# A part of y in PSUM, and another order of both mixers' lists

## What was changed

`y_out` multiplied the carried part of y (PSUM) by the decay and wrote the product to SBUF (`yoe`); it now writes it back to its own PSUM bank, and `y_add` reads it there, so the bank is released by the add. `y_out_s` does the same with the samples' product, and their sum too goes to PSUM, where the multiplication by silu(z) reads it; before, the bank was released before the sum. No operation is added or dropped.

The helpers of the four engines that took a whole unit are split to one part of it for each call, and `y_state` (the samples' C times their state) is parted from `own_state` (the samples' B times x). The lists of both mixers are then written anew, apart for each mixer, with index names `nx` (the unit after), `un`, `u1`, `u2`. In the second mixer C times the carried state (`y_before`), its product and its sum come in the step of `y_sum` (before: one step later), two projections of the next unit are drawn ahead, and projections and decays stand one by one between the other calls. In the first mixer conv comes at the head of the next step. The lists of ScalarE and GpSimd, not shown, are parted and reordered in the same manner (silu of the conv in the order 0, 2, 1, 3; loads of samples' states one at a time between their uses). Waits are added where the new order calls for them.

The diff, cut to the functions of the PSUM change, TensorE's two lists and VectorE's list of the second mixer:

```diff
...
 
-    def y_before(un):
+    def y_before(un, pr):
         u = un.u
         xc = k.xc[un.i % 2]
-        for pr in range(2):
-            p = k.take(pe, ('yo', u, pr), k.narrow)
-            pe.wait_ge(act_done, ('ST16', u))
-            for c in range(4):
-                cs = slice(c * 128, (c + 1) * 128)
-                i = mm(p[:, cs], k.ST16[:, c, pr * 128:(pr + 1) * 128], xc[:, 3, cs])
-            i.then_inc(mm_done.up(('yo', u, pr)), 1)
+        p = k.take(pe, ('yo', u, pr), k.narrow)
+        pe.wait_ge(act_done, ('ST16', u))
+        pe.wait_ge(act_done, ('xc', u, 3))
+        for c in range(4):
+            cs = slice(c * 128, (c + 1) * 128)
+            i = mm(p[:, cs], k.ST16[:, c, pr * 128:(pr + 1) * 128], xc[:, 3, cs])
+        i.then_inc(mm_done.up(('yo', u, pr)), 1)
...
+        pe.wait_ge(act_done, ('xc', u))
         for b in range(4):
             t = 8 * (4 * q + b)
             for pr in range(2):
                 i = mm(p[:, 256 + pr * 128 + t:256 + pr * 128 + t + 8], k.S16[q % 2][:, b, pr * 128:(pr + 1) * 128], k.xcs[un.g % 2][:, 3, t:t + 8])
         i.then_inc(mm_done.up(('yo', un.g, q), ('y', u)), 1)
+
+    def own_state(un, q):
+        u = un.u
         pe.wait_ge(pool_done, ('Bm', un.g, q))
         pe.wait_ge(dve_done, ('xw', u))
         for b in (0, 2):
...
+        if sb.first:
+            for i in range(0, len(units) + 3):
+                nx, un, u1, u2, u3 = near(units, i)
+                if u1:
+                    conv(u1)
+                if u2:
+                    y_sum(u2)
+                if i == 1:
+                    decay(u1, (0, 1, 2, 3))
+                if i == 17 and sb.first:
+                    pool_v(sb, 3, k.dense)
+                if u2:
+                    y_before(u2, 0)
+                if u1 and u1.i:
+                    decay(u1, (3,))
+                if un:
+                    proj(un, (0,))
+                    proj(un, (2,))
+                if u1 and u1.i:
+                    decay(u1, (2,))
+                if u1:
+                    turn_x(u1)
+                    turn_b(u1)
+                if u2:
+                    y_before(u2, 1)
+                if un:
+                    proj(un, (3,))
+                if i == 1:
+                    dt_turn(sb, sb.parts[1])
+                if u1:
+                    turn_cb(u1)
+                if un:
+                    proj(un, (1,))
+                if un and un.i:
+                    decay(un, (0,))
+                if u1:
+                    states(u1, 0)
+                    states(u1, 2)
+                if i == 17 and sb.first:
+                    pool_v(sb, 2, k.dense)
+                if u2:
+                    group_norm(u2, k.narrow)
+                if un:
+                    proj(un, (4,))
+                    proj(un, (5,))
+                if un and un.i:
+                    decay(un, (1,))
+                if i == 0:
+                    dt_sum(sb, sb.parts[1])
+                    dt_turn(sb, sb.parts[0])
+        else:
+            for i in range(-1, len(units) + 3):
+                nx, un, u1, u2, u3 = near(units, i)
+                sx, s0, s1, s2, s3, s4 = [x.smp if x else None for x in near(units, i) + near(units, i - 4)[1:2]]
+                if un:
+                    proj(un, (3,))
+                if u1:
+                    turn_b(u1)
+                if s1:
+                    turn_s(s1)
+                if un:
+                    proj(un, (2,))
+                if u1:
+                    states(u1, 0)
+                if s0:
+                    proj(s0, (2, 3))
+                if i == 1:
+                    dt_turn(sb, sb.parts[1])
+                if i == 1 and sb.s:
+                    dt_sum(sb, sb.parts[2])
+                if s1:
+                    y_state(s1, 1)
+                    own_state(s1, 0)
+                if s2:
+                    own_state(s2, 2)
+                if u1:
+                    states(u1, 2)
+                if i == 17 and sb.s:
+                    pool_v(sb, 3, k.dense, (0,))
+                if i == 18:
+                    pool_v(sb, 3, k.narrow, (1,))
+                if u2:
+                    group_norm(u2, k.narrow)
+                if un and un.i:
+                    decay(un, (0,))
+                if s3:
+                    group_norm(s3, k.narrow if i < 18 else (7,))
+                if un:
+                    proj(un, (4,))
+                if un and un.i:
+                    decay(un, (1,))
+                if i == 0:
+                    dt_sum(sb, sb.parts[1])
+                    dt_turn(sb, sb.parts[0])
+                if un:
+                    proj(un, (5,))
+                if s1:
+                    own_state(s1, 1)
+                if s0:
+                    proj(s0, (4, 5))
+                if s1:
+                    y_state(s1, 2)
+                if un and un.i:
+                    decay(un, (2,))
+                if s2:
+                    own_state(s2, 3)
+                if un:
+                    conv(un)
+                if un and un.i:
+                    decay(un, (3,))
+                if s1:
+                    y_sum_s(s1)
+                if u1:
+                    y_sum(u1)
+                if i == 1 and sb.s:
+                    dt_turn(sb, sb.parts[2])
+                if i == 0:
+                    decay(un, (0, 1, 2, 3))
+                if s0:
+                    conv_s(s0)
+                if nx:
+                    proj(nx, (0,))
+                if sx:
+                    proj(sx, (0, 1))
+                if u1:
+                    y_before(u1, 0)
+                if s0:
+                    y_state(s0, 0)
+                if un and sb.s:
+                    decay_pair(un, (0, 1))
+                if u1:
+                    y_before(u1, 1)
+                if nx:
+                    proj(nx, (1,))
+                if s0:
+                    decay_s(s0)
+                if un:
+                    turn_x(un)
+                if s1:
+                    y_state(s1, 3)
+                if un:
+                    turn_cb(un)
...
-    def y_out(un):
+        dve.wait_ge(mm_done, ('y', u, j))
+        e.scalar_tensor_tensor(k.y2[:, j, 0:n], xc[:, j, 0:n], vcol('dskip', 2 * g + j), k.of(('y', u, j))[:, 0:n], ALU.mult, ALU.add).then_inc(
+            dve_done.up(('yd', u, j), ('out', ('y', u, j))), 1)
+
+    def y_out(un, j):
         u, n = un.u, un.n
-        for j in range(2):
-            dve.wait_ge(mm_done, ('yo', u, j))
-            if un.sb.s:
-                dve.wait_ge(act_done, ('epm', u, j))
-            else:
-                dve.wait_ge(k.epm_in, ('epm', u))
-            e.tensor_tensor(k.yoe[:, j, 0:n], k.of(('yo', u, j))[:, 0:n], k.epm[:, j, 0:n], ALU.mult).then_inc(dve_done.up(('yoe', u, j), ('out', ('yo', u, j))), 1)
-
-    def y_add(un):
+        dve.wait_ge(mm_done, ('yo', u, j))
+        if un.sb.s:
+            dve.wait_ge(act_done, ('epm', u, j))
+        else:
+            dve.wait_ge(k.epm_in, ('epm', u))
+        p = k.of(('yo', u, j))
+        e.tensor_tensor(p[:, 0:n], p[:, 0:n], k.epm[:, j, 0:n], ALU.mult).then_inc(dve_done.up(('yoe', u, j)), 1)
+
+    def y_add(un, j):
         u, n = un.u, un.n
-        dve.wait_ge(dve_done, ('yd', u, 1))
-        dve.wait_ge(dve_done, ('yoe', u, 1))
-        for j in range(2):
-            e.tensor_tensor(k.y2[:, j, 0:n], k.y2[:, j, 0:n], k.yoe[:, j, 0:n], ALU.add).then_inc(dve_done.up(('ye', u, j)), 1)
+        dve.wait_ge(dve_done, ('yd', u, j))
+        dve.wait_ge(dve_done, ('yoe', u, j))
+        e.tensor_tensor(k.y2[:, j, 0:n], k.y2[:, j, 0:n], k.of(('yo', u, j))[:, 0:n], ALU.add).then_inc(dve_done.up(('ye', u, j), ('out', ('yo', u, j))), 1)
 
     def y_out_s(un):
         u, g = un.u, un.g
@@ -1332,26 +1482,27 @@
         if g:
             dve.wait_ge(dve_done, ('y_all', (1, g - 1, 2), 1))
         p = k.of(('y', u))
-        e.tensor_tensor(k.epms[:, :], p[:, 256:512], k.epms[:, :], ALU.mult).then_inc(dve_done.up(('yoe', u)), 1)
+        e.tensor_tensor(p[:, 256:512], p[:, 256:512], k.epms[:, :], ALU.mult).then_inc(dve_done.up(('yoe', u)), 1)
         for j in range(2):
             i = e.scalar_tensor_tensor(k.y2s[:, j, :], xc[:, j, :], vcol('dskip', 2 * g + j), p[:, j * 128:(j + 1) * 128], ALU.mult, ALU.add)
-        i.then_inc(dve_done.up(('yd', u), ('out', ('y', u))), 1)
+        i.then_inc(dve_done.up(('yd', u)), 1)
+        dve.wait_ge(dve_done, ('yoe', u))
         dve.wait_ge(dve_done, ('yd', u))
-        e.tensor_tensor(k.y2s[:, :, :], k.y2s[:, :, :], k.epms[:, :].rearrange("p (j t) -> p j t", j=2), ALU.add).then_inc(dve_done.up(('ye', u)), 1)
+        e.tensor_tensor(p[:, 256:512], k.y2s[:, :, :].rearrange("p j t -> p (j t)"), p[:, 256:512], ALU.add).then_inc(dve_done.up(('ye', u)), 1)
         dve.wait_ge(dve_done, ('ye', u))
         dve.wait_ge(act_done, ('sz', u))
```

(128 more changed lines are left out.)

420 lines of the change are left out of this document (291 added, 129 removed).

## What the kernel has to compute

```python
x, B, C = split(silu(conv(u @ w_in)))            # conv over 4 tokens
a_cs = cumsum(dt * A)                            # in a chunk
w_in = (C @ B.T) * exp(where(causal, a_cs[q] - a_cs[s], -inf)) * dt
y_diag = w_in @ x                                # inside the chunk
st = B.T @ ((exp(a_cs[-1] - a_cs) * dt) * x)     # what the chunk adds to the state
h_last, h_prev = scan(h * exp(a_cs[-1]) + st)    # the carried state
y_off = (C @ h_prev) * exp(a_cs)                 # the carried part of y
y = (y_diag + y_off + d_skip * x) * silu(z)
y = rmsnorm(y, per group)
```

## The kernel as it stood

| what | before |
|---|---|
| median of 3 runs | 2359.06 us (2358.93 to 2665.98) |
| the profiled execution, its own time | 2357.53 us |
| span of its slowest core | 2355.9 us (all cores 2344.0 to 2355.9) |
| mean granted TensorE clock, by core | 0.971 to 0.975 |
| TensorE (PE) busy | 2164.9 us, 92% of the span |
| VectorE (DVE), ScalarE (ACT), GpSimd (POOL) busy | 45%, 40%, 26% |
| chain that ended last | PE 75%, DVE 11%, issue 6%, ACT 5% |
| PE busy, from 295 to 590 us (most of the first mixer) | 272.2 of 295 us |
| PE busy, from 1295 to 1767 us (most of the second mixer) | 379.9 of 472 us |

### Profiler output for the unedited kernel

One profiled execution on the slowest core, in us unless ns is written; L12 is line 12 of the kernel. 1 busy time (PEld: TensorE's weight loads), 2 busy tenths in 40 slices (PEclk: granted clock), 3 DMA queues, 4 the chain that ended last, 5 costly groups with the idle time before them and its releaser, 6 DMA issues.

```text
span 2355.9 us, 41548 instructions; the slowest of 8 cores (2344.0 to 2355.9 us)
## 1 busy us (share of the span) xinstructions
PE 2164.9 (92%) x15058; PEld 1078.4 (46%) x15058; DVE 1071.4 (45%) x2060; ACT 947.3 (40%) x1699; POOL 602.8 (26%) x637
## 2 busy tenths in 40 slices
PE   6999889998999999989999878887878999999996
PEld 2444444444444444434554444444444555455543
DVE  2111478888523311263221476777778323422134
ACT  3110479896211211262110467776773311311124
POOL 2000135454100000031000246766672100000003
PEclk9999899999999999999999989999989999999998
DMA  9745535347774437279445416766668674333422
GB/s 156 104 57 75 121 47 87 68 82 105 97 143 74 75 54 108 45 170 197 63 68 76 126 34 151 160 149 152 145 148 166 98 141 74 60 61 51 73 45 81
DMA packets 217879, 234.93 MB, mean 100 GB/s; under 512 B 18224, under 2 KB 179984, under 8 KB 217552
## 3 DMA queue, kind: packets, MB, share of 16 engines
q0 software_dynamic: 174112, 139.78, 42.3%
q1 hardware_dynamic: 43568, 92.48, 12.5%
HBM read 331.73 MB, written 40.28 MB: 158 GB/s over the span
## 4 chain that ended last, share of the span: by engine, by line
PE 75%; DVE 11%; issue 6%; ACT 5%; POOL 1%; DMA 1%; SPq 1%; DVEq 0%; ACTq 0%; POOLq 0%
PE bank L368 74%; DVE sb_arena L1422 2%; DVE sb_arena L1398 2%; DVE sb_xn L1230 1%; ACT sb_arena L1026 1%; DVE sb_arena L1351 1%; DMA sb_arena<-xT 1%; DVE sb_arena L1433 1%; DVE sb_arena L1230 1%; ACT sb_arena L822 1%; DVE sb_S L1422 1%; ACT sb_arena L909 1%; PE bank L491 1%; ACT sb_arena L904 1%; SPq L1945 1%
## 5 line engine op out<-in xcount | busy, mean ns | idle before, releaser
L368 PE MATMUL bank<-sb_xn,sb_wsl 128*128 128x512 bf16 (+1 forms) x5232 | 1023.0, 351 | 31.5 <-DVE sb_arena L1433 17.7
L368 PEld LDWEIGHTS bank<-sb_xn,sb_wsl 128*128 128x128 bf16 x5232 | 472.4, 99 | 538.8 <-issue 68.9
L368 PE MATMUL bank<-sb_arena 128*128 128x512 bf16 (+5 forms) x2888 | 407.4, 290 | 73.5 <-DVE sb_arena L1433 13.2
L368 PE MATMUL bank<-sb_arena,sb_wsl 128*128 128x512 bf16 (+1 forms) x2096 | 405.9, 349 | 1.1 <-DVE sb_arena L1616 0.9
L1240 DVE TENSOR_TENSOR sb_arena<-bank,sb_arena 128x512 bf16<-128x512 f32 (+1 forms) x220 | 134.3, 612 | 480.5 <-PE bank L368 479.9
L843 ACT ACTIVATE sb_arena<-bank 128x512 f32<-128x512 f32 (+1 forms) x220 | 116.8, 533 | 506.6 <-PE bank L368 475.4
L368 PEld LDWEIGHTS bank<-sb_arena 128*128 128x128 bf16 (+2 forms) x2888 | 205.5, 102 | 250.5 <-issue 107.3
L368 PEld LDWEIGHTS bank<-sb_arena,sb_wsl 128*128 128x128 bf16 x2096 | 190.5, 99 | 200.5 <-issue 3.6
L368 PE MATMUL bank<-sb_xn,sb_arena 128*128 128x512 bf16 (+1 forms) x1168 | 226.2, 350 | 1.9 <-DVE sb_xn L1230 1.8
L822 ACT ACTIVATE sb_arena<-sb_arena 128x512 bf16<-128x512 f32 (+1 forms) x200 | 100.2, 556 | 290.7 <-DVE sb_arena L1252 222.2
L1252 DVE SCALAR_TENSOR_TENSOR sb_arena<-bank,sb_arena 128x512 f32<-128x512 f32 (+1 forms) x80 | 48.9, 611 | 244.7 <-PE bank L368 244.7
(11 more groups left out here) (158 smaller groups left out, 1949.0 us busy)
## 6 DMA issues: line engine op xcount, KB each, us to landing
sb_wsl<-w_gu POOLq DMA_DIRECT2D x25, 1024.0 KB, 15.9
sb_wsl<-w_in POOLq DMA_DIRECT2D x20, 1024.0 KB, 13.7
sb_wsl<-w_in POOLq DMA_DIRECT2D x32, 512.0 KB, 15.4
sb_arena<-ssm SPq DMA_DIRECT2D x32, 512.0 KB, 5.2
o_ssm_s<-sb_arena SPq DMA_DIRECT2D x32, 512.0 KB, 4.2
sb_arena<-w_gu POOLq DMA_DIRECT2D x13, 1024.0 KB, 13.9
sb_wsl<-w_d POOLq DMA_DIRECT2D x9, 1024.0 KB, 12.5
hscr<-sb_arena SPq DMA_DIRECT2D x4, 2048.0 KB, 8.1
```

Source lines behind the costliest of these rows:

```text
L368: return e.matmul(out, l, r, start=start, stop=stop)
```

## Measured

Faster: a run takes 3.0% less time than it did.

The changed kernel takes 2290.32 us against 2359.4 us (the kernel before with one more execution than the three above), a ratio of 0.9704 (95% interval 0.9682 to 0.9726): 69 us, or 3.0%, faster.

What follows compares the result with a forecast made beforehand. TensorE was taken to bound both mixers, in the second through waits in a strictly ordered list. Saving 25 us there and 5 us in the first mixer makes 30 us: 2359 less 30 is 2329 us, range 2290 to 2364.

Steps and rivals of the forecast that it cites:

- The write to PSUM moves nothing of note.: Product and sum of y: the product already reads PSUM, operations stay, DVE has room; a bank held one add longer is bearable.
- I take half of each as saved, 25 us.: Second mixer, TensorE's waits for samples' states (30.9 us), silu behind conv (10.0) and y's eviction (9.4): half of 50.3 us saved.
- A new order can save some 5 us there.: First mixer, 295 to 590 us: TensorE idles 23 us, mostly at the two ends; reordering saves some 5 us.
- The clock: Second mixer: should the fuller list also bring its clock to 1.00, the time lies nearer the low end.
- The way to 2375 us: Held banks and one wait ahead of everything cost about 1 us in each of 32 units, more than the gaps return.
- The range: Whole kernel: time between 2290 and 2364 us, around a forecast of 2329 us.

## Review

### Why the prediction was wrong

The time is 69 us lower, and 30 us were forecast. The direction and the place (the second mixer) were right. The size of the main term was wrong, the term for the first mixer came to nothing, and one of the mechanisms was wrong.

**The main cause.** The new lists let the four engines of the second mixer run side by side: TensorE's idle time there fell from 100.7 to 42.5 us, and that stage from 514.9 to 442.2 us, which is 72.7 of the 79.9 us on the core that was read (core 3). In the mean of the eight cores the stage went from 515.3 to 443.7 us, which is the whole gain. But the order alone doesn't get there. With the carried part of y and the samples' sum kept in SBUF the same lists brought the stage only to 481.7 us and the kernel to 2325.0 us; with the sums in PSUM and the old lists nothing was gained (519.1 us, 2360.6 us). Of the 72.7 us, 33.2 come from the order with the sums in SBUF, and 39.5 from PSUM once that order stands.

**"The write to PSUM moves nothing of note."** The prediction put the other part of the change, the product and the sum of y in PSUM instead of SBUF, at nothing. This step failed in kind. It looked at what the operations take in the old trace, where the sum of two SBUF inputs takes 689 ns, no longer than the product that reads PSUM (682 ns). It missed that GpSimd stood idle until the first of a unit's two sums was done: 73.8 us in the old trace, the largest of all waits for another engine there. As soon as the order ends that wait, GpSimd's work comes beside the sum, and a sum with both inputs in SBUF lasts until GpSimd's running operations have ended: 1435 ns for the prompt's, 2251 ns for the samples' (687 and 429 ns from PSUM). Those that ran beside GpSimd ended 0.55 to 0.56 us (the prompt's, in 24 of 25 cases) and 0.28 to 0.29 us (the samples', in all 8) behind one of its operations, and those without such an operation beside them kept 691 to 693 ns. That is 38.5 us of VectorE time, and the stage was 39.5 us longer; in that kernel the granted clock of the steady part was 0.94 and not 1.00, and the clock's share of the 39.5 us is not parted from the sums'. With the samples' sum alone put back to SBUF, 17 us of longer sums went with 14.3 us more in the time.

**"I take half of each as saved, 25 us."** This is the term that was mis-sized. It took half of TensorE's three longest waits in the second mixer, for the eviction of the samples' states, for silu behind the conv and for the eviction of y. The three, 50.3 us, fell to some 4 us (0.6, 1.8 and 1.8), so 46 us went and not 25. They were taken as three separate faults, each with a filler. The old trace can be read as one ring instead: VectorE waited 44.2 us for ScalarE's copy of x, was late with evictions, TensorE waited for these, and the others for TensorE. TensorE's idle time in the mixer fell by 58.2 us, more than the three waits together. Two causes of idle time in the order were shown. With the copy of x made late again and met before other work, VectorE waited 31.7 us for it and the kernel took 2315.5 us, 25 us more. With the projections on TensorE put back into blocks it took 2322.9 us, 33 us more. The ring itself is not shown: with the late copy TensorE's wait for the samples' states stayed at 2.2 us (28.7 us in the old order), and the time went into other waits.

**"A new order can save some 5 us there."** This was said of the first mixer, and it gave nothing: from the first scan of dt to the first merge, the mean of the eight cores was 346.8 us before and 347.5 us after. The one core that was read shows 5.4 us, since it was late in the kernel before.

**The clock.** It was named as a way to the low end and left out of the sum. In the steady part of the mixer it went from 0.97 to 1.00 (1375 to 1748 us before, 1370 to 1675 us after), with TensorE busy 81% there before and 95% after, and the mean projection of 128x512 went from 386 to 379 ns (both kernels from 1413 to 1649 us). TensorE's busy time in the stage fell by 14.8 us for the same matmuls; part of that is the clock, and how much the rows don't part. Why the clock rose stays open, since the busy share doesn't order the runs: 0.94 at 89% busy with the sums in SBUF, 0.99 at 89% with the copy of x late.

**The way to 2375 us** (the held banks and an early wait cost about 1 us in each of 32 units) didn't come: with the change TensorE waited 0.6 us for the samples' evictions and 1.8 us for y's. In the old order with the sums in PSUM, where the bank is held longer and nothing is gained, the stage took 515.9 us in the mean of the eight cores, against 515.3 us before. Its sum was off as well: 32 us of cost against 30 us of gain is 2361 us, and not 2375.

**The range.** The time lies at its low edge, 2290 us. That it fell inside is in part luck: the low end stood for a full clock on top of the waits, and 39.5 us of the stage hang on the PSUM part, which the prediction put at nothing. What stood against taking half of the waits was in the trace: in the steady part TensorE was 81% busy, and no other engine over 72%.

### What to carry to other kernels

Where several engines wait for each other and none is full, don't price the waits one by one: look for a wait that the others may follow from (here VectorE's for a copy on ScalarE was one), and take the busiest engine's own work as the bound. Before calling an operation's placement neutral, ask what the neighbour engine was doing when its duration was measured: a wait that the change removes may be what kept that duration short. Lists that were made together are changed together: GpSimd's old list among three new ones was slower than the kernel before (2388.3 us). And a difference of a few us is read over all cores, not on one: the slowest core of one execution may just be late there.

### What the runs showed that was not expected

- A VectorE sum with both inputs in SBUF took 689 ns in the old order and 691 to 3029 ns in the new, where GpSimd was busy beside most of them (128x512, f32); the samples' half as large sum took 923 to 3204 ns, against 425 ns in the old order. The same sums with one input in PSUM took 686 to 690 ns and 428 to 430 ns beside the same GpSimd work. Writing the product to PSUM instead of SBUF cost next to nothing (696 against 682 ns).
- GpSimd's side of it is small: its product of y and silu(z) took 1412 ns in the kernel before, where VectorE's second sum from SBUF was already running when it began, and 1262 ns after.
- The old GpSimd list under the new lists of the others cost 98 us over the change, 60.0 us of it TensorE standing for 8 loads: they were issued later behind GpSimd's other work, and took no longer from issue to landing (7.1 against 10.4 us). The granted clock of the stage was 0.87, against 1.00.
